# Six weight slots under the first tile of a two-layer decoder trunk, and layer 1's weight casts dealt over tiles 1 to 7

**Profile.** How to read it: one execution, slowest core, us unless ns; L and a number is a source line. 1 busy time by engine, 2 the same in 40 slices (tenths; PEclk the granted TensorE clock), 3 DMA queues, 4 the chain that set the end, 5 groups by cost and what they waited for, 6 DMA issues and landing times.

```text
span 2607.1 us, 44558 instructions; the slowest of 8 cores (2596.2 to 2607.1 us)
## 1 busy us (share of the span) xinstructions
PE 2407.0 (92%) x12328; PEld 1084.2 (42%) x12328; DVE 1763.1 (68%) x2658; ACT 1553.4 (60%) x3481; POOL 1088.4 (42%) x1226
## 2 busy tenths in 40 slices
PE   2778999999999999999899899899999999999997
PEld 0333444444444444444444444444444444444443
DVE  5564758676777767758748748758668667577573
ACT  3434555555556555756756856856766766667562
POOL 2342627273645543413416415525434344344251
PEclk9899999999999999999999999999999999999999
DMA  9999958686776857345235235245244344342342
GB/s 225 151 217 240 212 179 203 191 210 199 193 215 176 224 164 258 105 143 209 86 122 219 91 129 196 100 141 185 99 146 179 105 157 163 112 178 103 131 168 99
DMA packets 63600, 431.65 MB, mean 166 GB/s; under 512 B 7168, under 2 KB 7168, under 8 KB 25472
## 3 DMA queue, kind: packets, MB, share of 16 engines
q1 hardware_dynamic: 51120, 327.57, 38.2%
q0 software_dynamic: 6192, 40.41, 11.5%
q10 hardware_dynamic: 6048, 60.82, 6.3%
HBM read 418.31 MB, written 73.40 MB: 189 GB/s over the span
## 4 chain that ended last, share of the span: by engine, by line
PE 66%; ACT 11%; DMA 10%; DVE 7%; issue 4%; POOL 1%; DVEq 0%; ACTq 0%; SPq 0%; POOLq 0%
PE ps L327 40%; PE ps L368 14%; ACT win L723 8%; DMA wslot<-wbf 5%; DVE nmax L944 4%; PE ps L565 4%; DMA wslot<-wall 4%; PE ps L310 3%; PE ps L423 2%; DMA wbf<-wslot 1%; PE ps L529 1%; PE ps L386 1%; ACT ta L681 1%; POOL win L1177 1%; PE ps L495 1%
## 5 line engine op out<-in xcount | busy, mean ns | idle before, releaser
L327 PE MATMUL ps<-hn,wslot 128*128 128x512 bf16 x5632 | 1241.2, 382 | 53.9 <-DMA wslot<-wall 19.9
L893 DVE SCALAR_TENSOR_TENSOR ta<-ps,par_s,ta 128x511 f32<-128x511 f32 (+1 forms) x1408 | 962.1, 742 | 279.3 <-ACT ulast L686 239.2
L327 PEld LDWEIGHTS ps<-hn,wslot 128*128 128x128 bf16 x5632 | 553.0, 98 | 736.0 <-issue 87.5
L681 ACT ACTIVATE ta<-ps,par_s 128x512 f32<-128x512 f32 x704 | 543.3, 777 | 469.1 <-PE ps L327 468.5
L368 PE MATMUL ps<-actb,wslot 128*128 128x512 bf16 x2816 | 673.6, 380 | 26.7 <-ACT qT L728 10.8
L1085 POOL TENSOR_TENSOR actb<-ta 128x512 bf16<-128x512 f32 x352 | 451.6, 1283 | 421.5 <-ACT ta L665 416.5
L368 PEld LDWEIGHTS ps<-actb,wslot 128*128 128x128 bf16 x2816 | 262.9, 98 | 339.4 <-issue 60.5
L1075 POOL TENSOR_TENSOR ta<-ta,corr 128x4 f32<-128x4 f32 x308 | 100.6, 327 | 683.9 <-DVE ta L893 682.7
L1177 POOL TENSOR_TENSOR win<-win,rden 128x1024 bf16<-128x1024 f32 (+1 forms) x128 | 238.9, 1866 | 291.4 <-DVE rden L952 289.0
L633 ACT ACTIVATE sq<-h 128x512 bf16<-128x512 f32 x320 | 189.4, 623 | 223.7 <-PE ps L310 116.2
L723 ACT ACTIVATE win<-win,nmax 128x257 f32<-128x257 f32 (+1 forms) x512 | 252.5, 496 | 59.9 <-DVE nmax L944 59.8
(11 more groups left out here) (76 smaller groups left out, 1483.7 us busy)
## 6 DMA issues: line engine op xcount, KB each, us to landing
wslot<-wbf SPq DMA_DIRECT2D x205, 1024.0 KB, 5.8
wslot<-wbf SPq DMA_DIRECT2D x120, 704.0 KB, 4.8
wbf<-wall POOLq DMA_DIRECT2D x21, 1024.0 KB, 19.6
hmid<-h ACTq DMA_DIRECT2D x8, 2048.0 KB, 8.6
h<-hmid ACTq DMA_DIRECT2D x16, 1024.0 KB, 8.4
out<-h ACTq DMA_DIRECT2D x8, 2048.0 KB, 11.7
wslot<-wall POOLq DMA_DIRECT2D x11, 1024.0 KB, 28.0
wbf<-wslot SPq DMA_DIRECT2D x11, 1024.0 KB, 16.3
```

The lines of the kernel that those rows point to most:

```text
L327: mm = pe.matmul(ps[ch % 6][:, :], wslot[s][:, kc * 512 + sub * 128: kc * 512 + sub * 128 + 128], hn[:, kc, :], start=(kc == 0), stop=(kc ...
L681: act.activation(out=TA[k % 4][:, ag, :], in_=ps[ch % 6][:, :], func=AF.Identity, bias=pc(cb_col(l, jj, ag)), scale=pc(cw_col(l, 2, jj, ag ...
L893: dve.scalar_tensor_tensor(out=TA[k % 4][:, ag, sh:512], in0=ps[ch % 6][:, 0:512 - sh], scalar=pc(cw_col(l, tap, jj, ag)), in1=TA[k % 4][: ...
```

**Timings so far.**

| | before |
|---|---|
| time, median of 3 runs | 2600.78 us |
| profiled execution: time / span of its slowest core | 2608.15 us / 2607.1 us |
| TensorE busy | 2407.0 us (92%) |
| DMA busy, first 16 of 40 slices (tenths) | `9999958686776857` |
| TensorE busy, first 16 of 40 slices (tenths) | `2778999999999999` |
| granted TensorE clock, first 6 slices (tenths) | `989999` |
| cast HBM to HBM, `wbf<-wall`, 1024 KB, median to landing | 19.6 us (x21) |
| cast into a slot, `wslot<-wall`, 1024 KB, median to landing | 28.0 us (x11) |
| store of a slot, `wbf<-wslot`, 1024 KB, median to landing | 16.3 us (x11) |
| reload of a slot, `wslot<-wbf`, 1024 KB, median to landing | 5.8 us (x205) |

**Task.**

```python
D_MODEL = 1024; BATCH = 8; SEQ = 4096; D_FF = 2816     # per core: x is (4096, 1024) float32

h = x
for i in range(2):
    hn = rms_norm(h, norm_mix[i])
    if i == 0:
        mix = pool_mixer(hn, pool_w[0], pool_b[0], pool_scale[0])      # causal means, windows 2/4/8/16
    else:
        mix = swa_sink_attention(hn, w_qkv, b_qkv, sinks, w_o)         # 16 heads, window 128, sinks, ALiBi
    h = h + mix
    hn = rms_norm(h, norm_ffn[i])
    u = hn @ w_in[i]                                                   # 1024 x 5632
    c = causal_depthwise_conv3(u, conv_w[i]) + conv_b[i]
    h = h + (c[..., :D_FF] * silu(c[..., D_FF:])) @ w_out[i]           # 2816 x 1024
return rms_norm(h, norm_f)
```

**Change tried.**

- Under f = 0 the pieces rotate over six slots instead of four. The two new ones lie in buffers that only layer 1 uses: `qT` (the attention's queries) and the attention's bias tables, which become one tile `tab3`. Each of the six has its own load and store semaphore.
- From f = 1 on the reloads go on over the old four slots, starting at slot 1; the first reload of a slot waits for the last piece of f = 0 in it.
- The four layer 1 casts behind the first pieces are gone. All 22 blocks are dealt over tiles 1 to 7 by `1 + (i * 7 + 3) // 22`: three in each tile, four in tile 4, and in tile 7 blocks 19, 20 and 21 (the last is the half block), issued at chunks 2, 8 and 15 of 22.

```diff
+NSLOT0 = 6
...
-        tab = [sb(f"tab{i}", [128, 4, 256], F32) for i in range(3)]
+        tab3 = sb("tab3", [128, 3, 4, 256], F32)
+        tab = [tab3[:, i, :, :] for i in range(3)]
...
+        wslot.append(qT.reshape([128, SLOTC]))
+        wslot.append(tab3.bitcast(BF16).reshape([128, 3 * 2048])[:, 0:SLOTC])
...
-            s = i % NSLOT
             if i < NPIECE0:
-                return s, l_c[s], 16 * (i // NSLOT + 1)
-            return s, l_w[s], 16 * (i // NSLOT - (NPIECE0 - 1 - s) // NSLOT)
+                return i % NSLOT0, l_c[i % NSLOT0], 16 * (i // NSLOT0 + 1)
+            j = i - NPIECE0
+            return (j + 1) % NSLOT, l_w[(j + 1) % NSLOT], 16 * (j // NSLOT + 1)
...
-                s = i % NSLOT
-                piece_free(i - NSLOT)
-                if i - NSLOT < NPIECE0:
-                    sp.wait_ge(st_w[s], 16 * ((i - NSLOT) // NSLOT + 1))
+                j = i - NPIECE0
+                s = (j + 1) % NSLOT
+                if j < NSLOT:
+
+                    last = max(n for n in range(NPIECE0) if n % NSLOT0 == s)
+                    piece_free(last)
+                    sp.wait_ge(st_w[s], 16 * (last // NSLOT0 + 1))
+                else:
+                    piece_free(i - NSLOT)
...
             def cast_piece(i):
...
-                s = i % NSLOT
-                if i >= NSLOT:
-                    pool.wait_ge(st_w[s], 16 * (i // NSLOT))
-                    if i - NSLOT < 11:
-                        pool.wait_ge(pe_u, 4 * (i - NSLOT) + 4)
+                s = i % NSLOT0
+                if i >= NSLOT0:
+                    pool.wait_ge(st_w[s], 16 * (i // NSLOT0))
+                    if i - NSLOT0 < 11:
+                        pool.wait_ge(pe_u, 4 * (i - NSLOT0) + 4)
                     else:
-                        pool.wait_ge(pe_y, i - NSLOT - 10)
+                        pool.wait_ge(pe_y, i - NSLOT0 - 10)
...
-            CT = max(1, NT - 2)
-
-            EARLY = 4
+            CT = NT - 1
...
-                mine = [i for i in range(EARLY, NCAST) if 1 + (i - EARLY) * CT // (NCAST - EARLY) == f]
+                mine = [i for i in range(NCAST) if 1 + (i * CT + CT // 2) // NCAST == f]
...
-                    if f == 0 and jj % 2 == 1 and jj // 2 + NSLOT < NPIECE0:
-                        cast_piece(jj // 2 + NSLOT)
+                    if f == 0 and jj % 2 == 1 and jj // 2 + NSLOT0 < NPIECE0:
+                        cast_piece(jj // 2 + NSLOT0)
...
-            for i in range(NSLOT):
+            for i in range(NSLOT0):
                 cast_piece(i)
-            for i in range(EARLY):
-                cast_columns(i)
...
-                        for i in range(11 + NSLOT, NPIECE0):
+                        for i in range(11 + NSLOT0, NPIECE0):
                             cast_piece(i)
```

More of the change, by code:

```diff
@@ L128, in build @@
         l_w = [sem(f"l_w{i}") for i in range(NSLOT)]
-        l_c = [sem(f"l_c{i}") for i in range(NSLOT)]
-        st_w = [sem(f"st_w{i}") for i in range(NSLOT)]
+        l_c = [sem(f"l_c{i}") for i in range(NSLOT0)]
+        st_w = [sem(f"st_w{i}") for i in range(NSLOT0)]
         l_h = [sem(f"l_h{i}") for i in range(3)]
@@ L270, in sync_program @@
                 off, ncols = COLS[order[i][0], 0, order[i][2]]
-                s = i % NSLOT
-                sp.wait_ge(l_c[s], 16 * (i // NSLOT + 1))
+                s = i % NSLOT0
+                sp.wait_ge(l_c[s], 16 * (i // NSLOT0 + 1))
                 sp.dma_start(out=wbf_d[:, off:off + ncols], in_=wslot[s][:, 0:ncols]).then_inc(st_w[s], 16)
@@ L281, in sync_program @@
                 off, ncols = COLS[kind, 0 if f < NT else 1, k]
-                s = i % NSLOT
-                piece_free(i - NSLOT)
-                if i - NSLOT < NPIECE0:
-                    sp.wait_ge(st_w[s], 16 * ((i - NSLOT) // NSLOT + 1))
+                j = i - NPIECE0
[6 more added lines that the diff above has]
+                    piece_free(i - NSLOT)
                 if f == 1:
-                    j = i - NPIECE0
-                    sp.wait_ge(st_w[j % NSLOT], 16 * (j // NSLOT + 1))
+                    sp.wait_ge(st_w[j % NSLOT0], 16 * (j // NSLOT0 + 1))
                 if f == NT:
```

**Predicted.** DMA engines were taken to bound the kernel under tile 0 only, TensorE the later tiles. 25 us gained there less 2 us in tile 7 made 23 us, so 2578 us; the strongest opposite case was 2611 us, and a gain over 2% was ruled out.

**Effect.** Run time stayed within half a per cent, up by 0.38%.

The changed kernel took 2611.77 us (median of 19 runs, beside 2601.58 us for the kernel before). The ratio is 1.0038, with a 95% interval of 1.0025 to 1.0052: slower by about 10 us, where 23 us less were forecast. Executions in which a whole die ran at a lower clock for long are left out of every ratio here.

What follows compares the result with a forecast made beforehand.

Steps and rivals of the forecast that it cites:

- 25 us less under the first tile: Tile 0: of 30 us of DMA time for the four casts taken out, 25 us were counted as gain.
- 2 us more under tile 7: Tile 7: the kv reload behind the last cast ends at 1063 us, just when TensorE wants it; 2 us allowed.
- The fourth cast in tile 4: Tile 4 takes four casts; nothing was allowed for the fourth.
- the reload of kv: Tile 7: behind the last cast it takes 5.8 us, to 1063 us; TensorE wants it at 1063.47 us.
- 30 us, the DMA time of the four casts: Tile 0: four 1 MB casts at 7.5 us a MB, worth 30 us if the DMA engines stay full without them.
- GpSimd would issue the seventh piece late: Tile 0: GpSimd issues it only after its first gate, without early casts to fill the gap; 25 us counted of 30.
- DMA bound tile 0 before: Under tile 0 only, DMA engines bound the kernel, 9 tenths busy or more in the first five slices while TensorE idles.
- the casts cost some 7.5 us a MB: Casting queue: 48.0% of 420 us, 201.6 us, on 26.95 MB, so 7.5 us for each MB.
- a gain there carries to the end: All of tile 0's gain shifts the later tiles forward, since they are bound by TensorE.
- The way to the other side: Tile 7 casts take 20 to 30 us each, SyncE stops some 20 us, tile 0 gains 10 us: 2611 us; no chance given.

**Why the prediction was wrong.**

The prediction was 25 us less under the first tile, 2 us more under tile 7, 23 us less in all. What was measured is a gain of 18 us under the first tile on the slowest core, against a loss of 26 us under tiles 4 and 7: about 10 us slower in all. Two steps failed: the casts that were moved were put at 2 us in the tiles that take them, and TensorE's clock was not in the sum.

**The main cause of the slower time is where the casts went: tiles 4 and 7 lost 17 to 26 us.** On the slowest core tile 4 took 131.3 us instead of 123.1 and tile 7 195.8 instead of 178.2. With the last four casts moved on, behind the attention of tile 7 where nothing waits for them, both tiles went back to 122.9 to 123.7 and 178.2 or 178.3 us on all cores, and the ratio to the kernel before went from 1.0038 to 0.9943 (0.9926 to 0.996).

- *The fourth cast in tile 4 was put at nothing.* It cost 6 to 9 us, by core. A tile's input projection reloads 11 MB at about 3.1 us of DMA time a MB (37.3% of 420 us for 50.58 MB, before), 34 us, beside a 2 MB store and 2 MB of loads, about 12 us, in 76 us. Three casts of about 7.5 us (48.0% of 420 us for 26.95 MB) fit, four fill it: 34 + 12 + 30 is 76 us, an estimate. (The trace shows even less room: the DMA engines were 0.95 busy in these 76 us with three casts, in tile 3, and 0.96 with four.) In tile 4 the reload issued at 649.39 us took 28.5 us, where a slot gives TensorE some 20 us of lead (three pieces of 6.9 us).
- *Tile 7 was put at 2 us, for a wrong reason.* I looked at the reload of kv, the attention's first weight piece, which must wait for the last cast. SyncE's queue did stand there for 10 us, but TensorE showed no wait. The loss was earlier: the casts met the four bias tables that only this tile loads, and an input piece queued behind them took 35 us to land; TensorE waited 14.7 us for it, and lost 3 us more at 1.2 GHz behind the wait. The estimate made for tile 4 would have let this tile pass (34 + 12 + 19 for two and a half casts + 6 for the tables is 71 us of 76); the DMA engines were full only from 985 to 1030 us (0.95 busy), where the casts, the tables and the tile's other loads came together. The sum had asked what waits for the casts, and not what else is in the queues beside them.

**The second cause is the clock, which was not in the sum: 20 us on the cores that set the time.** Two of the eight profiled cores were granted 0.81 from 92.2 to 255.5 us, and tile 0 took 157.5 us on them, where the other six took 137. Both kinds were busy for 160 us or more of these 163. Over the eleven executions compared, the lower clock always came to whole pairs of cores (0 and 1, 2 and 3, and so on), one to three pairs in each; the 50 cores with a mean clock under 0.981 have a median span of 2605.7 us, the other 38 one of 2582.1 us. Each execution had at least one such pair, and its slowest core was one of them. The change did not bring this clock: in 15 executions of the kernel before, measured on one chip, 31 of 60 pairs have it too. But there it cost little, 2597.6 us against 2593.5 us (medians of 65 and 55 cores). With the casts moved on and five short pauses of TensorE (some 10 us in all) where its unbroken row begins, no core was at 0.81 in the profile, tile 0 took 148 to 149 us on all, and the kernel took 2572.01 us: ratio 0.989 (0.9873 to 0.9908). That the pauses did it is not shown: on the same chip the kernel without them, run once, had no core at 0.81 either and took 2569.47 us.

The Trainium skill, "TensorE: Matmul & The Clock Gate", Part 1, tells of a peak-current limiter that takes the TensorE clock of a die to 13/16, which is 0.8125, and holds it while the load lasts. The level agrees with this trace. The extent does not agree: here it came in pairs of cores, not whole dies, and ended after 163 us with matmuls going on at full clock.

**Either loss alone would have left a gain.** Cores at full clock ended at 2577.7 to 2587.0 us with the losses of tiles 4 and 7 in them, and the kernel without those losses took 2585.55 to 2587.87 us. Only both together turned the sign.

**The gain under tile 0 was sized too small, 25 us against 35 to 39 at full clock.** I took 30 us, the DMA time of the four casts, as the most that could come, and took 5 off because GpSimd would issue the seventh piece late. With the casts taken out and four slots kept, tile 0 fell by 17 and 20 us on the two cores at full clock; the two added slots brought the other 16 to 20, since TensorE then had no wait for a cast in the whole tile, nor one for GpSimd's issue. With the slots alone, the four casts in place, the ratio was 1.0001 (0.9982 to 1.002). So the slots have no gain of their own to be added: they count only once the DMA engines have room. And once TensorE is never hungry it becomes the bound, so its clock, which cost nothing while DMA was the bound (with the slots alone, all eight cores at 0.81 and tile 0 at 170 to 173 us as before), is paid in full.

**What held.** DMA bound tile 0 before, the casts cost some 7.5 us a MB, and a gain there carries to the end: tiles 2, 3, 5 and 6 and all of layer 1 kept their lengths. The way to the other side that the prediction named ended at 2611 us, the measured time, but that is luck. Its casts of 20 to 30 us in tile 7 came (20.5 us to land), but not what it made of them: it had tile 0 gaining only 10 us because GpSimd's issue paces it, and a stop of SyncE's queue of 20 us at kv, where it was 10 us and TensorE did not wait.

What stays open: what sets off the 0.81. With six slots and the early casts it came on all eight cores of the profiled execution, with the casts alone on six, in the change on two to six, in the kernel with late casts on two, six and two in three executions on one chip and on none in one on another, and in the profile of before on none, though most other executions of that kernel have pairs with the low mean clock. With TensorE paced through the whole first input projection, no pair had it in four executions, 0 of 16, on a chip where four other kernels had low pairs in 33 of 34; so this pacing very probably keeps it away. Why is open: TensorE also stands still again and again under the first tile of the kernel before, which had low pairs all the same.

**What to carry to other kernels.**

Background transfers that are moved out of a starved stretch have to be costed in the stretch that takes them: add up the DMA time of what is already there, the one-off loads above all, and not only over the whole tile but where the transfers meet. A tile that takes three casts for nothing can lose 6 to 9 us to a fourth. When a starved TensorE is fed, ask what bounds it next: here the granted clock took back some 20 of 35 to 39 us, on some cores only, and the slowest core is the one that is timed. Look at the spans and clocks of all cores before reading the trace of one.

**What the runs showed of the hardware that I had not expected.**

- A granted clock of 0.81 that lasts to a common time: it began between 91 and 95 us after the start and ended between 253 and 256 us on each such core of the change and of the two runs with one part alone, whether TensorE was at 556 or at 621 matmuls in that stretch.
- It comes to pairs of neighbouring cores: in all eleven compared executions of the change both cores of a pair had a low mean clock, or neither. It costs some 24 us where TensorE is the bound (2605.7 against 2582.1 us) and 4 us where DMA is, in the kernel before (2597.6 against 2593.5 us).
- Twenty waits of TensorE under the first tile, 36 us in all, went with its absence on 16 of 16 pairs, where four other kernels on that chip had low pairs in 33 of 34 compared executions. For five pauses of 10 us in all the same is not shown: 0 of 16 pairs, but on a chip where the kernel without them, run once, had 0 of 4.
